# Mask rows sent as 16 rows and 1 row instead of 17 rows at once

**Profile.** How to read it: one execution, slowest core, us unless ns; L and a number is a source line. 1 busy time by engine, 2 the same in 40 slices (tenths; PEclk the granted TensorE clock), 3 DMA queues, 4 the chain that set the end, 5 groups by cost and what they waited for, 6 DMA issues and landing times.

```text
span 1202.7 us, 26693 instructions; the slowest of 8 cores (1190.2 to 1202.7 us)
## 1 busy us (share of the span) xinstructions
PE 1061.5 (88%) x9015; PEld 583.3 (49%) x9124; DVE 688.2 (57%) x1197; ACT 730.0 (61%) x1175; POOL 367.1 (31%) x468
## 2 busy tenths in 40 slices
PE   2679999935888897899998998999999999999997
PEld 2445557913445454455554444444444444444443
DVE  3777763743455542543203996888888888822222
ACT  4766652547977886888995996555555555411111
POOL 3766633520211422333201222333333333300000
PEclk9989999866999998999998999999999999999999
DMA  8982115211111112110051771333223322223332
GB/s 235 194 221 89 38 12 88 65 27 13 14 14 14 14 7 53 30 37 29 24 120 39 231 223 44 58 64 65 53 53 53 54 53 37 70 71 105 123 123 88
DMA packets 92020, 88.53 MB, mean 74 GB/s; under 512 B 66320, under 2 KB 69392, under 8 KB 91628
## 3 DMA queue, kind: packets, MB, share of 16 engines
q1 hardware_dynamic: 81168, 64.58, 19.2%
q0 software_dynamic: 10720, 22.24, 11.3%
HBM read 86.84 MB, written 16.78 MB: 86 GB/s over the span
## 4 chain that ended last, share of the span: by engine, by line
PE 55%; SPq 26%; issue 7%; DVE 6%; POOL 2%; DMA 2%; ACT 1%; DVEq 0%; POOLq 0%; ACTq 0%
PE ps L1106 25%; SPq L590 15%; PE ps L1130 13%; PE ps L1018 6%; SPq L575 4%; PE ps L1045 4%; SPq L569 3%; SPq L595 2%; PE ps L843 2%; DMA win<-win 1%; DVE h L1614 1%; DVE n L1623 1%; SPq L599 1%; SPq L582 1%; PE ps L1073 1%
## 5 line engine op out<-in xcount | busy, mean ns | idle before, releaser
L1261 ACT ACTIVATE PT<-ps 128x1024 bf16<-128x1024 f32 x320 | 296.5, 1046 | 54.2 <-PE ps L1018 52.8
L1106 PE MATMUL ps<-nT,wup 128*128 128x512 bf16 x1374 | 306.2, 380 | 4.9 <-DVE acc L1637 2.9
L1106 PEld LDWEIGHTS ps<-nT,wup 128*128 128x128 bf16 x1408 | 135.3, 97 | 166.1 <-issue 5.7
L1313 ACT ACTIVATE acc<-ps,vecs 128x512 f32<-128x512 f32 x176 | 127.1, 773 | 136.7 <-PE ps L1106 136.7
L1018 PE MATMUL ps<-QT,KT 96*128 96x512 bf16 (+6 forms) x672 | 189.3, 370 | 16.9 <-DMA QT<-maskq 13.5
L1045 PEld LDWEIGHTS ps<-Vt,PT 128*128 128x128 bf16 (+1 forms) x2496 | 111.9, 98 | 102.4 <-issue 66.9
L1045 PE MATMUL ps<-Vt,PT 128*128 128x65 bf16 (+1 forms) x2496 | 132.7, 195 | 27.4 <-ACT PT L1261 11.8
L776 POOL TENSOR_TENSOR actT<-sg,acc 128x510 bf16<-128x510 f32 x88 | 95.5, 1086 | 198.2 <-ACT sg L1320 196.2
L1635 DVE SCALAR_TENSOR_TENSOR acc<-ps,vecs,acc 128x510 f32<-128x510 f32 x176 | 131.0, 744 | 43.1 <-ACT acc L1313 43.0
L1130 PE MATMUL ps<-wdn,actT 128*128 128x512 bf16 x690 | 151.4, 379 | 0.7
L1637 DVE SCALAR_TENSOR_TENSOR acc<-ps,vecs,acc 128x510 f32<-128x510 f32 x176 | 131.7, 748 | 18.3
(11 more groups left out here) (187 smaller groups left out, 1440.3 us busy)
## 6 DMA issues: line engine op xcount, KB each, us to landing
xt<-xw SPq DMA_DIRECT2D x32, 512.0 KB, 4.6
wup<-wup POOLq DMA_DIRECT2D x22, 512.0 KB, 5.1
xt<-xp SPq DMA_DIRECT2D x16, 512.0 KB, 9.0
h_spill<-h SPq DMA_DIRECT2D x64, 128.0 KB, 2.3
h1r<-h_spill SPq DMA_DIRECT2D x16, 512.0 KB, 4.3
out<-outs SPq DMA_DIRECT2D x15, 512.0 KB, 3.6
wdn<-wdn POOLq DMA_DIRECT2D x22, 256.0 KB, 5.8
swT<-R SPq DMA_DIRECT2D x256, 8.0 KB, 1.8
```

The source lines that it names most:

```text
L1106: mm = e.matmul(ps[:, b0 + z, :], wups[j % 4][:, kc, z * 128:(z + 1) * 128], nT2[:, kc, k, 0:SEG], start=(kc == 0), stop=(kc == 7))
L1261: e.activation(PTs[g % 3][:nk, 0:w], ps[:nk, b0:b0 + 2, :].rearrange("p b c -> p (b c)")[:, 0:w], AF.Exp, scale=SCALE).then_inc(s_exp, 1)
L1313: e.activation(accs[m % 3][z][:], ps[:, up_bank(m) + z, :], AF.Identity, bias=vecs[:, V_FB + cc:V_FB + cc + 1], scale=vecs[:, V_FW + cc * ...
```

**Starting point.**

| core | span us | TensorE's wait for maskq us | TensorE's wait for DVE QT L1583 us |
|---|---|---|---|
| 0 | 1202.7 | 13.5 | 5.6 |
| 1 | 1193.8 | 12.0 | not in the top rows |
| 2 | 1198.0 | 7.8 | 5.8 |
| 3 | 1199.4 | 11.7 | 3.3 |
| 4 | 1198.6 | 9.1 | 4.5 |
| 5 | 1190.2 | 6.2 | not in the top rows |
| 6 | 1197.1 | 7.0 | 4.0 |
| 7 | 1193.4 | 8.0 | not in the top rows |

**Task.**

```python
def one_block(args):
    qi, ci = args
    s = jnp.einsum('bqhd,bkhd->bhqk', qi, k, preferred_element_type=jnp.float32) * scale
    visible = ci[:, None] >= chunk_id[None, :]
    s = jnp.where(visible[None, None], s, NEG)
    p = jax.nn.softmax(s, axis=-1)
    return jnp.einsum('bhqk,bkhd->bqhd', p.astype(v.dtype), v)
...
u = causal_depthwise_conv(a * jax.nn.sigmoid(gate), conv_w, conv_b)
u = jax.nn.silu(layer_norm(u, conv_ln_g, conv_ln_b))
mix = jnp.concatenate([rms_norm(u, conv_out_g), rms_norm(o, attn_out_g)], axis=-1)
h = h + mix @ w_out
```

**Patch.** Each transfer of 17 mask rows is replaced by one of the first 16 rows and one of the last row. The wait counts 20 transfers instead of 12 (each adds 16). Bytes, tiles and everything else stay.

```diff
         for i in range(4):
             e.dma_start(KTs[i][64:96, :], krotT[:, :]).then_inc(s_msk, 16)
-            e.dma_start(KTs[i][96:113, :], maskk_d.ap()).then_inc(s_msk, 16)
-            e.dma_start(QTs[i][96:113, :, :].rearrange("p k c -> p (k c)"), maskq_d.ap()).then_inc(s_msk, 16)
+            for (r0, r1) in ((0, 16), (16, 17)):
+                e.dma_start(KTs[i][96 + r0:96 + r1, :], maskk_d.ap()[r0:r1, :]).then_inc(s_msk, 16)
+                e.dma_start(QTs[i][96 + r0:96 + r1, :, :].rearrange("p k c -> p (k c)"), maskq_d.ap()[r0:r1, :]).then_inc(s_msk, 16)
...
                 if gidx[u] == 0:
-                    e.wait_ge(s_msk, 16 * 12)
+                    e.wait_ge(s_msk, 16 * 20)
```

**Effect.** Run time went down by 0.65%.

The kernel took 1196.08 us (median) with the change and 1205.36 us before; the ratio is 0.9935, with a 95% interval of 0.9922 to 0.9949. The profiled execution's span went from 1202.7 us (core 0) to 1194.5 us (core 2, its slowest). The forecast of 1193 us lay 3 us too low, inside its range.

A forecast was written before the change was run, and what follows sets the result against it. TensorE was taken as bound by a mask transfer where the change acts. Core 0 gains about 15 us, other cores 4 to 12; the slowest ends near 1189 us of span, 13 to 14 less. Forecast 1193 us, range 1187 to 1199.

The forecast's parts named there:

- The main cause: Mask transfers before the first score: 17 rows seem to use one DMA engine; 16-row pieces should spread over all.
- the lost stalls pay for the extra issues: SyncE's mask issues: eight extra cost 8 x 0.6 = 5 us, but its stalls go; masks land near 240 us.
- the first wait: TensorE's 13.5 us mask wait before core 0's first score; layer norm's rstd at 255.0 us limits the gain to about 9 us.
- a warmer clock: TensorE near the first scores on core 0: a warmer clock returns perhaps 1 us.
- the second wait: TensorE's 5.6 us query wait at 467 us on core 0: goes, as SyncE's issues come some 15 us earlier.
- The rival that the masks act only by delaying SyncE: Early wout loads, masks untouched: bring the change's whole gain, ratio 0.9935 or less; no chance stated.

**Why the prediction was right, and where its sum was too large.**

**The main cause.** The change is faster because a transfer of 17 rows runs on one DMA engine and one of 16 rows on all. Before, 0.22 MB took 8 us near 240 us, at 7.2% of sixteen engines (1.15 engines), and TensorE stood 6.2 to 13.5 us ahead of its first score, 9.4 us in the mean of the eight cores. With the change the same queue moved 1.54 MB in 10 us at 89%, and that wait is gone. With each transfer cut in halves of columns instead, as many transfers but still 17 rows in each, the kernel took 1204.2 us against 1204.0 us before, at 6.4% of sixteen engines (1.02 engines), with one packet in flight for 97% of the time; with the change 15 or more were in flight for 78% of the time. So it is the rows and not the number or size of the pieces. The Trainium skill, on the page "DMA: Bandwidth & Descriptors", section "Why a DMA increments its semaphore by 16 and not by 1", states that a transfer runs on the largest number of engines up to 16 that divides the slowest dimension (of size above 1) of both its sides. That makes 1 for 17 rows and 16 for 16 rows, and the trace agrees: 1.02 to 1.15 engines with 17 rows, 89% of sixteen with the change.

**Right: the lost stalls pay for the extra issues.** The prediction charged 5 us for eight more issues and held that the lost stalls pay for them. On core 0 a one-row transfer is accepted in about 0.25 us, so the eight cost about 2 us, and issues of up to 4.60 us fell to 0.6 us. The masks were all issued by 231.5 us on core 0. The prediction had them land near 240 us; they landed at 233 to 240 us over the cores, and no first score waited for them.

**Right in kind, too large for the typical run: the first wait.** The prediction said that not all of the wait comes back, since the layer norm's rstd is ready only near 255 us, and put the gain at about 9 us on core 0 and 1 us more for a warmer clock. The rstd came at 256.5 us, and TensorE waited 3.83 us for it, so on core 0 of these two executions the term was 9.7 us. But 13.5 us was the longest wait of eight cores in one execution, on the core that was the slowest there. With the mean wait of 9.4 us the term is 9.4 - 3.8 = 5.6 us. Measured by itself, with two later loads of wout issued early on both sides so that the later wait was out of the way, moving the masks to 16 and 1 rows took the mean from 1198.9 to 1193.9 us, 5.0 us with a standard error of 1.4 us. The 1 us for the clock is shown by no run: on core 0 the granted clock was 0.50 from 252 to 267 us, around the first scores with the change, which is the 1.2 GHz level, after TensorE had been busy for 2.8 of the 6 us before; and its mean over the 30 us from the first score was 0.67 both before and with the change.

**Wrong: the second wait.** The step that failed is that SyncE's later issues would come 15 us earlier, so that the wait of 5.6 us for a query near 467 us would go. That query's work waits for a GpSimd addition that stands behind a scaling of wout, and GpSimd waited 24.85 us for the load of that wout. SyncE came early out of the masks, and then stood 10.8 us for the convolution's last product, a wait that was in the program and that the mask issues had hidden. Its first issue of the convolution's result (swT) moved from 243.0 to 242.7 us on core 0. What it won was the backlog that it no longer met behind the masks: the first eight of these issues had taken 17.1 us, and now 26 took 17.7 us, so the loads of wout began 9.9 us earlier on core 0 (465.8 to 456.0 us). TensorE came 8.1 us earlier too, so the wait there fell by 1.8 us only. It did not vanish but fell, in the mean of the even cores, from 5.0 us to 2.2 us. With SyncE's wait for the convolution taken out, its issues began near 232 us, that wait was gone on all cores, and the even cores gained 2.9 us more; the odd cores lost 1.5 us, and why was not tried.

**The sum as it should have stood.** On the even cores, which set the time, 5.6 us of the first wait and 2.8 us of the second make 8.4 us; their mean span fell by 8.6 us. On the odd cores, most of which have no second wait, the first gives 5.6 us, and 5.0 us were measured. The waits are those of one profiled execution on each side, so agreement this close is in part luck. The prediction had 15 us for core 0 and 13 to 14 us for the slowest, half as much again as the 8.8 us measured; it held by the width of its range.

**The rival that the masks act only by delaying SyncE** falls only in part. With the masks left at 17 rows and two of SyncE's later loads issued early, the kernel went from 1204.0 to 1198.9 us, more than half of what the change brings: the even cores gained 6.0 us, the odd ones 0.2 us. But the wait for the masks stayed whole there, and ending it too, with the masks at 16 and 1 rows, took another 5.0 us (to 1193.9 us); and the change gave the odd cores 5.0 us. So the first wait is a cost of its own. The change alone, which ends the first wait and shortens the second, gives 8.8 of these 10.1 us. The exact split stays open: single executions scatter by 1.2 us before and by 1.6 to 2.6 us in the experiments (standard deviation), of which there are 4 to 7 each, so the 5.0 us may well be 2 or 8.

**What to carry to other kernels.**

Look at the share of sixteen engines while a transfer is awaited: in this kernel 6 or 7% meant that one engine did it all, and the number of rows was what to change, not the size of the pieces. The share alone does not say so: with the change the same queue shows 6.1% from 240 to 248 us, when it carries only small transfers (0.06 MB) that nobody waits for. What tells them apart here is that the large transfer is awaited and that one packet is in flight at a time. A queue that is freed early gains only up to its next wait in program order, so read the program behind the stall before counting the time as won. Size a wait from the mean over the cores and not from the slowest core of one execution, where it is a long draw.

**What was not expected of the hardware.**

On core 0 SyncE accepts a one-row transfer in 0.22 to 0.32 us and a 16-row one in 0.56 to 0.60 us (over the cores 0.22 to 0.42 us, and mostly 0.56 to 0.67 us), so an extra issue of one row costs about half of what the prediction charged. The number of rows by itself does not explain the price: before, while there was room, 17 rows took 0.30 to 0.59 us on core 0, and 32 rows 0.51 to 0.56 us. The 256 issues of the convolution's result (swT) have a median of 601 ns on the even cores and 587 ns on the odd ones in both kernels, with one program for all; 256 x 14 ns is 3.6 us, which goes with the later wait for a query being found on the even cores for the most part. Why the two differ was not tried.
